# A weight stream in 1 MiB chunks: the last twelve chunks are issued only when the chunk two ahead has landed

## The chip, the cores and the metric

The kernel runs on all 8 cores of one Trainium2 chip. A time is the device time of one launch in microseconds, that of the slowest core; the time of a kernel is the median of its runs. A profile is one execution, recorded on every core; unless a row says otherwise it is that of the slowest core.

## The reference

One decoder layer in float32 for one sequence of 256 positions and width 1024, cut to what matters here:

```python
proj = einsum('bsd,de->bse', x, w_in)              # w_in 1024 x 2560
q, k, v, xr, gr = split(proj)                      # five parts of 512
attn = moba_attention(q, k, v)                     # 8 heads, causal, ALiBi
xr = causal_depthwise_conv(xr, conv_w, conv_b)
lru = rg_lru(xr, ...) * gelu(gr)                   # gated linear recurrence
mix = concat([attn, lru]) @ w_out                  # w_out 1024 x 1024
x = layer_norm(alpha * x + mix, ln1_g, ln1_b)
h = square(relu(x @ w_up + b_up))                  # w_up 1024 x 4096
x = layer_norm(alpha * x + h @ w_down + b_down, ln2_g, ln2_b)   # w_down 4096 x 1024
```

All weights together are 46 MiB. Each core produces 32 of the 256 output positions.

## The kernel before, in words

Every core reads every weight once, so each brings 46 chunks of 1 MiB (128 partitions of 8 KB) from HBM. The chunks are numbered in the order in which TensorE needs them: 0 to 9 `w_in` (the recurrence's input, keys, queries, values, the gate branch), 10 to 13 `w_out`, 14 to 29 `w_up`, 30 to 45 `w_down`. They go into `ring`, 17 slots of 1 MiB; chunk n lies in slot n modulo 17.

SyncE (SP in the profile) issues all of them from one unrolled loop, on one queue. `used(n)` names the semaphore and the count by which TensorE has read chunk n: `up_used` for the chunks of `w_up`, `down_used` for those of `w_dn`. Before it issues chunk n, from 17 on, SP waits for `used(n - 17)`, that is until the slot is free. `arrived(n)` names the semaphore of the slot and the count at which the chunk has landed; a transfer raises it by 16, one for each of the DMA engines that carry a share of it. In the kernel before, TensorE alone waits on `arrived`. The last chunk, 45, is issued as four transfers (half of it, a quarter, and two eighths) with semaphores of their own, `last_in`, so that TensorE can start on its parts.

After the attention and the recurrence TensorE runs the output projection, the first layer norm's small steps, then the up projection: `up(u, k)`, four matmuls for each chunk, 16 chunks. The down projection follows: `down(f)`, four matmuls for each half chunk, f from 0 to 31. Between some of these stand `keep_busy` transposes of the identity (the table `WARM`: three after f = 23, 24, 25, 26 and 29, six after f = 27), whose results nobody reads. After the last `down` come the second layer norm, on VectorE and ScalarE with one small matmul, and the output's transfer, which SP issues at its last step behind a wait for `y_ok`.

Nothing is issued by SP between chunk 45 and the output, and no other engine issues transfers of data.

Of the kernel before, what the change touches and what calls it, by code (L numbers as in the profile page):

```python
# [39 lines left out]
LAST = [(0, QW // 2), (QW // 2, QW * 3 // 4), (QW * 3 // 4, QW)]  # L40
CHUNK = 2048
RING = 17
BLK = 64
WARM = {23: 3, 24: 3, 25: 3, 26: 3, 27: 6, 29: 3}
ALPHA = 2.0 ** 0.25
# [17 lines left out]
def hybrid_layer(nc, xt_d, w_in_d, w_out_d, w_up_d, w_dn_d, gate_d, par_d, rows_d, out_d):  # L63
    with ExitStack() as ctx:
        def sb(name, shape):
            return ctx.enter_context(nc.sbuf_tensor(name, shape, F32))

        def sem(name):
            return ctx.enter_context(nc.semaphore(name))


        ring = sb("ring", [P, RING, CHUNK])
        xt = sb("xt", [P, KT, SEQ])
        xq = sb("xq", [P, QW])
        par = sb("par", [P, N_PAR])

        rows = ring[0:G, RING - 2:, :].rearrange("p r c -> p (r c)")[:, 0:N_ROWS]
        ident = sb("ident", [P, P])
# [40 lines left out]

        slot_in = [sem(f"slot_in{n}") for n in range(RING)]  # L120
        last_in = [sem(f"last_in{n}") for n in range(1 + len(LAST))]
# [31 lines left out]
        def slot(n):  # L153
            return ring[:, n % RING, :]

        def arrived(n):

            return slot_in[n % RING], 16 * (n // RING + 1)

        def used(n):  # L160

            if n < K0:
                return xr_ok, 2 * (n - XR0 + 1)
            if n < Q0:
                return k_ok, 2 * (n - K0 + 1)
            if n < V0:
                return q_ok, 1
            if n < GR0:
                return v_ok, 2
            if n < OUT0:  # L170
                return gr_ok, 1
            if n < UP0:
                return mix_used, n - OUT0 + 1
            if n < DN0:
                return up_used, n - UP0 + 1
            return down_used, n - DN0 + 1
# [4 lines left out]
        @block.sync  # L181
        def _(sy):

            sy.dma_start(slot(0), w_in_d[0]).then_inc(slot_in[0], 16)
            sy.dma_start(xt[:, :, :], xt_d).then_inc(xt_in, 16)
            sy.dma_start(rows, rows_d).then_inc(rows_in, 16)
            sy.dma_start(par[:, :], par_d).then_inc(par_in, 16)
            for n in range(1, N_CHUNKS):
                src = (w_in_d[n] if n < OUT0 else w_out_d[n - OUT0] if n < UP0 else w_up_d[n - UP0] if n < DN0
                       else w_dn_d[n - DN0])  # L190
                if n == RING - 2:
                    sy.wait_ge(spread_ok, N_ROWS // 512)
                if n >= RING:
                    sy.wait_ge(*used(n - RING))
                if n == N_CHUNKS - 1:

                    for h, c in enumerate([slice(0, D)] + [slice(D + G * a, D + G * b) for a, b in LAST]):
                        sy.dma_start(slot(n)[:, c], src[:, c]).then_inc(last_in[h], 16)
                else:
                    sy.dma_start(slot(n), src).then_inc(slot_in[n % RING], 16)  # L200
                if n == 1:
                    sy.dma_start(gate_c, gate_d).then_inc(gate_in, 16)
            sy.wait_ge(y_ok, 1)
            sy.dma_start(out_d, y[:, :]).then_inc(out_done, 16)
            sy.wait_ge(out_done, 16)
# [3 lines left out]
        def _(pool):  # L209
# [23 lines left out]
            for h in range(2):  # L233
                r = slice(h * BLK, (h + 1) * BLK)
                if h == 1:
# [475 lines left out]
def _layouts(inp):  # L711
# [11 lines left out]
        "gates": np.ascontiguousarray(np.stack([np.asarray(inp["w_rg"])[0], np.asarray(inp["w_ig"])[0]])  # L723
                                      .reshape(2, JT, P, BLK).transpose(2, 0, 1, 3)),
        "par": np.ascontiguousarray(np.concatenate(
# [41 lines left out]
```

## Time and profile before

| | us |
|---|---|
| median of 2 runs | 161.0 (160.89 to 161.1) |
| the profiled execution's own time | 162.8 |
| span of its slowest core, 4 | 161.1 |
| spans of its eight cores | 157.6 to 161.1 |
| TensorE busy on core 4 | 121.8 (76%) |
| bytes read from HBM by core 4 | 49.60 MB, 309 GB/s over the span |

The span goes from the first to the last instruction of a core; the profiled execution's own time is 1.7 us longer than its longest span. The executions without a profile took 161.0 us. The profile's times are from the start of the core's own span.

### The profile page before, as it was taken

How to read it: one execution, taken by the hardware profiler on the slowest of the kernel's cores; microseconds unless marked ns; L12 is line 12 of the kernel's file. 1: busy time of each engine (PE TensorE's matmuls, PEld its weight loads, DVE VectorE, ACT ScalarE, POOL GpSimd, SP SyncE). 2: the span in 40 equal slices, each digit the busy share in tenths (PEclk: the TensorE clock that was granted, in tenths of full speed). 3: DMA queues.
4: the chain of work that ended last, by engine and by line, in shares of the span. 5: the costliest groups of instructions: out<-in, count | busy, mean ns of one | idle time of the engine just before them, and what ended most of it. 6: DMA issues, size and time to landing. Idle time of an engine off the chain costs nothing.

```text
span 161.1 us, 2081 instructions; the slowest of 8 cores (157.6 to 161.1 us)
## 1 busy us (share of the span) xinstructions
PE 121.8 (76%) x897; PEld 65.4 (41%) x897; DVE 32.2 (20%) x89; ACT 29.6 (18%) x56; POOL 6.1 (4%) x22
## 2 busy tenths in 40 slices
PE   0019999999999899999769996468825824778970
PEld 0017868478888644466322230013311211222440
DVE  0006039920030486203230030021000000000023
ACT  3000020410599716153110010000100000000000
POOL 7000610000000000000000000000000000000000
PEclk9999999969999999998855998555796595555598
DMA  4999999999999999999999999999999999999500
GB/s 126 267 281 322 337 334 350 360 321 338 358 344 332 350 338 344 350 342 336 350 342 334 293 338 334 317 338 342 315 342 360 342 346 358 319 350 300 199 6 33
DMA packets 7649, 49.87 MB, mean 310 GB/s; under 512 B 980, under 2 KB 1364, under 8 KB 1748
## 3 DMA queue, kind: packets, MB, share of 16 engines
q1 hardware_dynamic: 7640, 49.74, 92.4%
q8 instruction: 7, 0.11, 0.3%
q14 instruction: 2, 0.02, 0.0%
HBM read 49.60 MB, written 0.13 MB: 309 GB/s over the span
## 4 chain that ended last, share of the span: by engine, by line
PE 48%; DMA 45%; SPq 3%; DVE 2%; issue 1%; ACT 0%
DMA ring<-w_dn_dram 21%; PE bank L259 20%; DMA ring<-w_up_dram 17%; PE bank L325 9%; DMA xt<-xt_dram 6%; PE bank L417 4%; PE bank L252 3%; SPq L200 3%; PE bank L305 2%; PE bank L437 2%; PE bank L292 2%; PE bank L372 2%; PE bank L394 1%; PE bank L359 1%; PE bank L339 1%
## 5 line engine op out<-in xcount | busy, mean ns | idle before, releaser
L259 PE MATMUL bank<-xt,ring 128*128 128x256 f32 x128 | 32.6, 419 | 11.3 <-DMA xt<-xt_dram 11.3
L417 PE MATMUL bank<-ring,decay 128*32 128x256 f32 (+2 forms) x272 | 26.6, 528 | 14.0 <-DMA ring<-w_dn_dram 14.0
L259 PEld LDWEIGHTS bank<-xt,ring 128*128 128x128 f32 x128 | 26.9, 213 | 17.2 <-DMA xt<-xt_dram 11.3
L394 PE MATMUL bank<-ring,root 128*32 128x512 f32 x128 | 19.3, 750 | 4.7 <-DMA ring<-w_up_dram 4.2
L417 PEld LDWEIGHTS bank<-ring,decay 128*32 128x32 f32 x272 | 9.0, 140 | 28.3 <-DMA ring<-w_dn_dram 18.7
L325 PE MATMUL bank<-ring,xt 128*128 128x512 f32 x32 | 14.2, 595 | 0.0
L394 PEld LDWEIGHTS bank<-ring,root 128*32 128x32 f32 x128 | 4.0, 127 | 18.0 <-issue 9.0
L680 DVE BATCH_NORM_STATS2 part_stats<-bank 128x6 f32<-128x256 f32 x1 | 0.4, 432 | 46.7 <-PE bank L417 46.7
L325 PEld LDWEIGHTS bank<-ring,xt 128*128 128x128 f32 x32 | 5.9, 191 | 7.1 <-issue 7.1
L534 ACT ACTIVATE dev<-neg_var,eps 128x1 f32<-128x1 f32 x1 | 0.3, 294 | 42.4 <-DVE neg_var L689 42.4
L532 ACT COPY decay<-bank 128x512 f32<-128x512 f32 x2 | 1.2, 585 | 31.2 <-PE bank L401 31.2
L668 DVE TENSOR_TENSOR gate_r<-bank,spread 128x512 f32<-128x512 f32 x2 | 1.4, 691 | 23.6 <-PE bank L394 23.6
L581 DVE SCALAR_TENSOR_TENSOR xc<-xrp,par,xc 128x256 f32<-128x256 f32 x12 | 5.8, 485 | 0.4
L437 PE MATMUL bank<-ident 128*128 128x128 f32 x21 | 5.0, 373 | 0.0
L252 PE MATMUL bank<-ring,spread_w 4*128 4x512 f32 x10 | 4.8, 608 | 0.0
L437 PEld LDWEIGHTS bank<-ident 128*128 128x128 f32 x21 | 3.0, 182 | 4.5 <-issue 4.5
L372 PE MATMUL bank<-ring,cat 128*32 128x256 f32 x64 | 4.4, 437 | 0.0
L305 PE MATMUL bank<-ring,xt 128*32 128x128 f32 x128 | 4.1, 283 | 0.0
L475 ACT COPY xrp<-bank 128x256 f32<-128x256 f32 x4 | 1.5, 372 | 14.2 <-PE bank L259 14.2
L305 PEld LDWEIGHTS bank<-ring,xt 128*32 128x32 f32 x128 | 3.5, 113 | 1.1 <-issue 1.1
L597 DVE TENSOR_TENSOR gate_i<-gate_i,xc 128x1024 f32<-128x1024 f32 x1 | 1.2, 1225 | 13.4 <-ACT gate_i L490 13.4
L292 PE MATMUL bank<-xc,gate_w 128*128 128x256 f32 x16 | 3.6, 379 | 0.0
(129 smaller groups left out, 82.6 us busy)
## 6 DMA issues: line engine op xcount, KB each, us to landing
ring<-w_up_dram SPq DMA_DIRECT2D x16, 1024.0 KB, 26.2
ring<-w_dn_dram SPq DMA_DIRECT2D x15, 1024.0 KB, 33.5
ring<-w_in_dram SPq DMA_DIRECT2D x10, 1024.0 KB, 21.6
ring<-w_out_dram SPq DMA_DIRECT2D x4, 1024.0 KB, 33.7
xt<-xt_dram SPq DMA_DIRECT2D x1, 1024.0 KB, 10.1
ring<-w_dn_dram SPq DMA_DIRECT2D x1, 512.0 KB, 31.9
prob<-gates_dram SPq DMA_DIRECT2D x1, 256.0 KB, 13.2
ring<-w_dn_dram SPq DMA_DIRECT2D x1, 256.0 KB, 31.2
```

The source lines that it names most:

```text
L200: sy.dma_start(slot(n), src).then_inc(slot_in[n % RING], 16)
L252: pe.matmul(bank[2 + n][:, :], spread_w[:, :], rows[:, 512 * n:512 * (n + 1)], start=True, stop=True).then_inc(spread_ok, 1)
L259: i = pe.matmul(dst, w[:, j % 2, k, :], xt[:, k, :], start=k == 0, stop=k == KT - 1)
L292: i = pe.matmul(bank[(0, 1, 6, 7)[j]][:, n * SEQ:(n + 1) * SEQ], gate_w[:, n, j, :], xc[:, j * SEQ:(j + 1) * SEQ], start=True, stop=True)
L305: i = pe.matmul(dst[g * OWN:(g + 1) * OWN, 0:P], xt[:, k, FIRST_OWN:], w[:, k % 4, g * P:(g + 1) * P], start=k == 0, stop=k == KT - 1)
L325: i = pe.matmul(bank[4 + s][:, :], xt[:, k, s * P:(s + 1) * P], w[:, k % 4, :], start=k == 0, stop=k == KT - 1)
L339: i = pe.matmul(bank[2 + n][g * OWN:(g + 1) * OWN, 0:SEQ], qt[:, h, :], kt[:, h // 2, :], start=True, stop=True)
L372: i = pe.matmul(bank[3][g * OWN:(g + 1) * OWN, 0:QW], cat[:, k, :], w[:, n % 2, g * QW:(g + 1) * QW], start=n == 0, stop=n == KT - 1)
L394: i = pe.matmul(bank[4 + u][g * OWN:(g + 1) * OWN, :], x1_t[:, k % 2, (k // 2) * OWN:(k // 2 + 1) * OWN], w[:, g, :], start=k == 0, stop=k ...
L417: i = pe.matmul(bank[1][g * OWN:(g + 1) * OWN, a:c], h_t[:, u, b, g0 * OWN:(g0 + 1) * OWN], w[:, G * a + g * (c - a):G * a + (g + 1) * (c ...
L437: pe.transpose(bank[7][:, 0:P], ident[:, :], ident[:, :])
L581: V.scalar_tensor_tensor(dst, xrp[:, j, t:t + SEQ], par[:, c:c + 1], bias_t[:, j, :] if t == 0 else dst, ALU.mult, ALU.add).then_inc(conv_ ...
```

## The change

From chunk 34 on, SP also waits until chunk n - 2 has landed before it issues chunk n; that is 12 waits, for n from 34 to 45. The wait stands ahead of the wait for the slot. For chunk 45 it stands ahead of all four of its transfers. Chunks 0 to 33 are issued as before.

```diff
@@ -40,6 +40,7 @@
 LAST = [(0, QW // 2), (QW // 2, QW * 3 // 4), (QW * 3 // 4, QW)]
 CHUNK = 2048
 RING = 17
+AHEAD, PACED = 2, 34
 BLK = 64
 WARM = {23: 3, 24: 3, 25: 3, 26: 3, 27: 6, 29: 3}
 ALPHA = 2.0 ** 0.25
@@ -190,6 +191,8 @@
                        else w_dn_d[n - DN0])
                 if n == RING - 2:
                     sy.wait_ge(spread_ok, N_ROWS // 512)
+                if n >= PACED:
+                    sy.wait_ge(*arrived(n - AHEAD))
                 if n >= RING:
                     sy.wait_ge(*used(n - RING))
                 if n == N_CHUNKS - 1:
```

## Rows read from the trace of the kernel before

**Rows 1.** The page: span, GB/s in 40 slices, the data queue (packets, MB, share).

```profile
span 161.1 us, 2081 instructions; the slowest of 8 cores (157.6 to 161.1 us)
...
GB/s 126 267 281 322 337 334 350 360 321 338 358 344 332 350 338 344 350 342 336 350 342 334 293 338 334 317 338 342 315 342 360 342 346 358 319 350 300 199 6 33
...
q1 hardware_dynamic: 7640, 49.74, 92.4%
```

**Rows 2.** Spans and mean granted clock of two cores.

```profile
core 1: 159.8 us, clock 0.842
...
core 4: 161.1 us, clock 0.817
```

**Rows 3.** SP's waits from 80 to 125 us: total, times, longest.

```profile
SPq L200 <- PE bank L394: 19.5, 10, 6.1
```

**Rows 4.** Issues of chunks 32, 33, 34 and 44: instruction ns, start; us to landing.

```profile
L200 SPq DMA_DIRECT2D ring<-w_dn_dram x1: 328/328/328, 86.9 to 86.9; - x1
DMA to landing us min/median/max: 27.6/27.6/27.6
...
L200 SPq DMA_DIRECT2D ring<-w_dn_dram x1: 328/328/328, 88.3 to 88.3; - x1
DMA to landing us min/median/max: 28.9/28.9/28.9
...
L200 SPq DMA_DIRECT2D ring<-w_dn_dram x1: 766/766/766, 89.2 to 89.2; - x1
DMA to landing us min/median/max: 32.3/32.3/32.3
...
L200 SPq DMA_DIRECT2D ring<-w_dn_dram x1: 3863/3863/3863, 117.2 to 117.2; - x1
DMA to landing us min/median/max: 34.6/34.6/34.6
```

**Rows 5.** The same for the last of chunk 45's four transfers.

```profile
L198 SPq DMA_DIRECT2D ring<-w_dn_dram x1: 3337/3337/3337, 131.4 to 131.4; - x1
DMA to landing us min/median/max: 22.9/22.9/22.9
```

**Rows 6.** Stretches: length, busy PE, PEld, DVE, ACT, POOL, clock, DMA share, GB/s.

```profile
114.50:151.80 37.30, 23.34 (x203) 8.24 (x205) 0.00 (x0) 0.58 (x1) 0.00 (x0) 0.64 0.98 334
...
150.00:151.00 1.00, 1.00 (x9) 0.19 (x6) 0.00 (x0) 0.00 (x0) 0.00 (x0) 0.50 0.94 349
151.00:152.00 1.00, 1.00 (x7) 0.54 (x11) 0.00 (x0) 0.00 (x0) 0.00 (x0) 0.50 0.32 112
152.00:153.00 1.00, 1.00 (x11) 0.33 (x4) 0.00 (x0) 0.00 (x0) 0.00 (x0) 0.67 0.07 28
153.00:154.00 1.00, 1.00 (x18) 0.66 (x19) 0.00 (x0) 0.00 (x0) 0.00 (x0) 1.00 0.07 25
```

**Rows 7.** The output: its issue, us to landing, GB/s in 40 slices of 158.9:161.1.

```profile
158.97 0.35 SPq L204 DMA_DIRECT2D out_dram<-y  x1
...
out_dram<-y SPq DMA_DIRECT2D x1, 128.0 KB, 1.7
...
GB/s 0 0 0 0 0 0 0 0 0 0 0 0 0 0 0 0 93 205 298 372 372 317 354 243 112 19 0 0 0 0 0 0 0 0 0 0 0 0 0 0
```

**Rows 8.** The first chunk: its issue, and GB/s in 40 slices of 0.5:6.5.

```profile
0.81 0.38 SPq L184 DMA_DIRECT2D ring<-w_in_dram  x1
...
GB/s 0 0 0 0 0 0 0 0 0 0 0 0 492 55 0 437 218 218 164 437 382 382 328 437 328 437 218 164 437 273 601 218 437 164 328 109 55 55 164 55
```

**Rows 9.** TensorE's last down steps on core 4, in order of time.

```profile
146.13 1.08 PE L417 MATMUL bank<-ring,decay 128*32 128x256 f32 x8 [0.56 <-DMA ring<-w_dn_dram]
...
149.82 1.08 PE L417 MATMUL bank<-ring,decay 128*32 128x256 f32 x8
...
154.96 1.08 PE L417 MATMUL bank<-ring,decay 128*32 128x256 f32 x32
```

**Rows 10.** The same on core 1, its last wait for data.

```profile
151.88 1.07 PE L417 MATMUL bank<-ring,decay 128*32 128x256 f32 x16 [0.21 <-DMA ring<-w_dn_dram]
```

## The prediction

> **What bounds the kernel now.** Read the page's DMA part first. From the second tenth of the span to its last but one the core moves 320 to 360 GB/s without a gap, and the data queue is at work for 92.4% of the time of all 16 engines [rows 1]. Then the stretch in which the change acts. Chunk 32 lands at 86.9 + 27.6 = 114.5, chunk 44 at 117.2 + 34.6 = 151.8, so 12 chunks take 37.3 us, 3.11 each; in that stretch TensorE works for 23.3 us of 37.3 while the DMA engines are busy for 98% at 334 GB/s [rows 4, 6]. The transfers are the bound, and a chunk's wait in the queue costs nothing: chunk 34 is issued at 89.2 and lands 32.3 us later, about ten chunks behind its turn [rows 4].
>
> Third, how the stream ends. The last piece lands at 131.4 + 22.9 = 154.3 [rows 5]. But the rate falls from 349 GB/s to 112 in the microsecond after 151 and is 28 and 25 GB/s after that, with 7% of the engines' time in use, which is one engine of 16 [rows 6]. So one engine is the last by about 3.1 us, and every landing counted above is its landing, since a chunk has landed only when all of its 16 shares have.
>
> Fourth, the end of the chain. On core 4 TensorE last waits for data at 146.13 (chunk 42) and then works without a pause to 156; chunk 45's last part is taken up after 154.96 [rows 9]. Its end goes with the landing of chunk 42, not of the last piece. On core 1 TensorE still waits at 151.88 and the core ends 1.3 us earlier, at 159.8 [rows 2, 10].
>
> **The change part by part.** *Does it bind?* SP has issued chunk 34 at 89.2, and the new wait holds it to 114.5 [rows 4]. It binds for all 12 chunks. In place of about ten chunks in the queue there are at most two. What is queued behind the waiting SP is only the later chunks and, far behind, the output at 158.97 [rows 7]. The 19.5 us that SP waits for TensorE in this stretch [rows 3] are absorbed by the longer wait. Twelve waits on a sequencer that has nothing else to do: 0.
>
> *Can two chunks keep the engines fed?* From the landing of chunk n - 2 to the first bytes of chunk n passes the wake-up and the issue. The trace has no transfer issued into a nearly empty queue while data is wanted, so I bound it. The output is issued at 158.97; its bytes begin at slice 16, 158.9 + 16 x 0.055 = 159.8, so 0.8 us [rows 7]. The first chunk is issued at 0.81, and its bytes begin at slice 12, 0.5 + 12 x 0.15 = 2.3, so 1.5 us [rows 8]. I take 0.9 (the warm one, with 0.1 for the wake-up) and keep 1.5. Meanwhile chunk n - 1 is in work for 3.11 us. The engine that lands last always has its share of n - 1 left and so never runs dry: 0.9 and 1.5 are both below 3.11.
>
> *The engines in front.* One that is ahead of the last by more than 3.11 - 0.9 = 2.2 us runs dry. At chunk 34 the others are ahead by some 3 to 4 us (3.1 at the end [rows 6], where the last engine has already run alone; I add up to 1 for that). They have finished chunk 33, landing 117.2 [rows 4], at 113.2 to 114.1, and get chunk 34 at 115.4: a pause of 1.3 to 2.2 us for 15 of 16 engines, once. After it they lead by only 2.2 us.
>
> *What the pause costs and gives.* The bytes that they don't move were not the bound. The last engine goes on. In the crowd it has 334 / 16 = 20.9 GB/s, alone 25 to 28 [rows 6], so in the pause it gets 0.2 to 0.34 us ahead for each microsecond: 0.3 to 0.7, say 0.5. But it also loses this at the end, where it now runs alone for about 2 us and not 3. So chunks 34 to 44 land 0.5 us earlier and the last piece at about 154.3 as before.
>
> *What is late next.* The 4 transfers of chunk 45 are now issued when chunk 43 has landed, at about 151.8 - 3.1 = 148.7; four issues at the undisturbed 328 ns [rows 4] are done by 150.0, and the bytes of the last are there by 150.9 to 151.5, before chunk 44 is through. Hidden; if chunk 43 should come more than 0.3 us late, the loss is one for one.
>
> *The sum.* Core 4 is tied to chunk 42: -0.5. Core 1, tied to the last piece, 0; it is 1.3 us shorter. Against it stands that an engine that falls back by chance used to cost nothing while it was ahead of the last one, and now its lag counts as soon as it exceeds the 2.2 us: 0 to +0.5, I take +0.3. Profiled execution 162.8 - 0.5 + 0.3 = 162.6; against the median of 161.0 that is 160.8.
>
> The Trainium skill gives a fixed cost of about 2.0 us for a transfer, most of it the receipt of the last write (DMA: Bandwidth & Descriptors, Anatomy of one DMA), for the path issued from GpSimd. The output here needs 1.7 us from issue to landing, bytes included, so this trace shows less. By 2.0 in place of 0.9 the permitted lead would be 1.1 us.
>
> **The rivals.** *Slower: the slowest of 16 sets every chunk.* I took the lag of the last engine for a debt that is paid once. If it arises anew in each chunk (another engine is last each time, or the first bytes come later under load than the idle queue at 158.97 shows), the period becomes half of (gap + lead + an engine's own work). With 0.9, 3.1 and 3.11 it is 3.56, +0.45 for each of 12 chunks, +5.4. With an uncontended share, 65.5 KB at 27 GB/s = 2.43, it is 3.22, +0.11 a chunk, +1.3. With a gap of 1.5 both are 0.3 a chunk higher, up to +9. It decides from a lead of 2.2 us that is rebuilt each time. For it: core 4's lead is above that. Against it: the bytes of the last engine are really outstanding after 152 [rows 6], which is a debt in data and not in receipts. The middle of the first two is +3.4: 164.4.
>
> A rule that speaks for this rival stands in the same page of the Trainium skill, under Latency and other measured facts: HBM's access takes 0.2 us on average and 2 us at high load. No row of this trace shows a first byte under load.
>
> *Faster: freed bandwidth works off the lag.* The stream is shared, so engines that pause give their part to the late one, and to the neighbouring cores. If the debt were paid whenever it arises, all 16 would end together: the tail from 151.8 to 154.3 goes, -2.5 at best, 158.5. For it: 25 to 28 GB/s alone against 20.9. Against it: that gain is a quarter of the time alone, and 15 engines stand still for it.
>
> *It does nothing.* The wait would be passed at once if chunk n - 2 had always landed by the time the slot came free. Chunk 34 is issued 25.3 us before chunk 32 lands, so this is nearly excluded; it would give 161.0.
>
> **How the numbers follow.** Forecast (a pause once, then the same rate), 160.8, own range 159.8 to 162.2: 0.66. Slower rival, 164.4: 0.22. Faster rival, 158.5: 0.10. Nothing, 161.0: 0.02. For 8 in 10 the range takes the forecast whole, the upper side up to the slower rival's middle, and the lower side to just above the faster one's best: 158.8 to 164.6. A measurement of this kernel can tell about 2% from no change, that is 157.8 and 164.2. Slower by over 2%: about 0.7 of the slower rival, 0.15. Faster by over 2%: 0.04. Within: 0.81.
>
> **What would show it.** In the profile after: chunk 34 issued at about 114.5 and landing some 6 us later and not 32; each issue of the last twelve about 3.1 us after the one before, each taking about 0.33 us and not 3 to 4; one dip of the DMA share at 114 to 116 and none after; 334 GB/s up to 150; the tail of one engine 2 us and not 3; core 4's last wait for data at about 145.6. Wrong, if the DMA share stays below 0.95 through the stretch or the issues are over 3.3 us apart (then the slower rival), or if the 15 engines and the last one stop within a microsecond (the faster one).

## The result, and the profile after

| | before | after |
|---|---|---|
| median | 161.41 us (160.63 to 163.01, 10 runs) | 167.51 us (166.52 to 169.68, 11 runs) |
| spans of the eight cores in the profile | 157.6 to 161.1 | 161.2 to 165.4 |

The ratio is 1.0357 (95% interval 1.0317 to 1.0398): the change costs 6.1 us. That is above the range of the forecast.

The page of the changed kernel, core 0 (the slowest), shows where to look; the rows answer to [rows 1]:

```profile
span 165.4 us, 2093 instructions; the slowest of 8 cores (161.2 to 165.4 us)
...
DMA  5999999999999999999999999998998988997910
GB/s 164 283 306 315 337 357 295 359 351 329 349 361 325 345 351 335 325 347 353 335 349 327 311 337 327 347 359 295 240 335 254 277 258 349 275 331 259 232 51 32
```

Up to slice 27, about 112 us, the rate is as before; from there on it is 240 to 349 GB/s where it was 315 to 360. The issues and their landings, as in [rows 4]: all eleven from chunk 34 to 44 first, then chunk 34 (issued at 111.7, when chunk 32 landed) and chunk 44 alone, then the last of chunk 45's four, which answers to [rows 5].

```profile
L203 SPq DMA_DIRECT2D ring<-w_dn_dram x11: 327/328/328, 111.7 to 147.6; - x11
DMA to landing us min/median/max: 5.8/7.0/8.8
...
L203 SPq DMA_DIRECT2D ring<-w_dn_dram x1: 328/328/328, 111.7 to 111.7; - x1
DMA to landing us min/median/max: 5.8/5.8/5.8
...
L203 SPq DMA_DIRECT2D ring<-w_dn_dram x1: 328/328/328, 147.6 to 147.6; - x1
DMA to landing us min/median/max: 6.9/6.9/6.9
...
L201 SPq DMA_DIRECT2D ring<-w_dn_dram x1: 458/458/458, 151.8 to 151.8; - x1
DMA to landing us min/median/max: 7.9/7.9/7.9
```

So the waits bind, and SP loses nothing by itself (328 ns an issue). From the landing of chunk 32 (111.7) to that of chunk 44 (147.6 + 6.9 = 154.5) pass 42.8 us where core 4 needed 37.3 [rows 4]; the last piece lands 5.2 us after that where it was 2.5 [rows 4, 5]. The chain of waits of the same core (start, length, what) is now nothing but a loop through the landings:

```profile
114.96 7.57 DMA ring<-w_dn_dram
122.55 7.05 DMA ring<-w_dn_dram
129.62 6.81 DMA ring<-w_dn_dram
136.44 7.02 DMA ring<-w_dn_dram
143.48 6.77 DMA ring<-w_dn_dram
```

Each step is one issue to its landing, which releases the issue after the next: 7.04 us on average for two chunks, 3.5 a chunk, against 3.11. The stretches of core 0, with the columns of [rows 6], show what the time is made of:

```profile
110.00:112.00 2.00, 2.00 (x16) 0.91 (x8) 0.00 (x0) 0.00 (x0) 0.00 (x0) 0.50 0.99 348
112.00:114.00 2.00, 1.15 (x17) 0.42 (x16) 0.00 (x0) 0.59 (x1) 0.00 (x0) 0.96 0.77 221
...
116.00:118.00 2.00, 0.56 (x16) 0.33 (x16) 0.00 (x0) 0.00 (x0) 0.00 (x0) 1.00 0.68 172
...
120.00:122.00 2.00, 0.00 (x0) 0.00 (x0) 0.00 (x0) 0.00 (x0) 0.00 (x0) 0.50 0.75 295
...
114.96:150.27 35.31, 19.19 (x166) 6.48 (x166) 0.00 (x0) 0.00 (x0) 0.00 (x0) 0.56 0.92 286
```

The DMA share dips again and again and not once; over the whole stretch it is 0.92 at 286 GB/s, against 0.98 at 334 [rows 6]. So the rate falls by more than the share of time in which the engines are at work. GB/s in 40 slices of 0.1 us from 119 to 123 shows one dip of the rate from near, and below it stand the stretch in which it lies and the whole 4 us, with the columns of [rows 6]:

```profile
GB/s 492 164 328 410 164 82 82 164 0 164 0 0 82 0 164 410 328 164 82 655 164 164 901 246 164 901 246 164 901 164 164 573 573 164 492 655 164 410 655 164
...
119.00:120.40 1.40, 0.00 (x0) 0.00 (x0) 0.00 (x0) 0.00 (x0) 0.00 (x0) 0.50 0.99 152
...
119.00:123.00 4.00, 0.42 (x4) 0.20 (x8) 0.00 (x0) 0.00 (x0) 0.00 (x0) 0.50 0.96 299
```

The views book a packet (one row of 8 KB) in the slice in which it starts. From 119.5 to 120.4 few packets start, but the engines are not dry: they are busy for 99% of the 1.4 us, with packets begun at about 119 that take up to 1.8 us each where most take 0.31. So two things cost rate here, engines without work and packets that take longer.

The packet records of the traces tell the two apart. On an engine that has work the next packet starts at the end of the one before, to a few ns; where none does, the engine has run dry. For all eight cores, after the engines' shares of chunks 35 to 43, this happens in 374 of 1152 cases, in the kernel before in 33. It seldom happens to the engine that lands last: in 10 of 72 cases, before in 1. That engine is mostly not the same as in the chunk before: where its packets can be followed without doubt, 57 times for chunks 34 to 43, it is last again in 14 (before, 17 of 49, but there the others have work meanwhile).

The first packet after a dry spell is slow as well, 0.75 us on average from 118 to 148 us, against 0.39 for the others (0.38 in the kernel before). As means of the eight cores in this stretch, the share falls from 1.00 to 0.96 and the rate from 342 to 304 GB/s: some 4% is time without work, and the rest of the 11% is slower packets. Over the whole way from chunk 32 to 44, the first pause included, an engine is without work for 2.8 us, before for 0.15; that is 2.6 of the 4.2 us that the way takes longer, and slower packets are the other 1.6.

For the table below I took, from the landings in the traces, the mean of all eight cores.

| kernel | landing of chunk 32 to 44, us per chunk | chunk 44 to the last piece, us | first to last engine of a chunk (35 to 44), us |
|---|---|---|---|
| before | 3.09 | 2.9 | 3.5 |
| the change | 3.44 | 4.7 | 1.5 |

12 x 0.35 = 4.2 us in the chunks and 1.8 us in the tail make 6.0 us, counted from the landing of chunk 32. That this is so near to the 6.1 us of the medians is in part chance: in the profiled execution of the change chunk 32 lands 0.9 us earlier (112.4 for 113.3), so that the last piece lands 5.0 us later (158.3 for 153.3) and the mean span is 4.9 us longer. The first three of the twelve chunks, which hold the one pause that I had forecast, take 0.6 us more than before (9.9 for 9.3), the other nine 3.6 us (31.4 for 27.8).

### The profile page after: what moved, and what is told of

It is laid out like the page before. It is cut to its first block, busy times and chain, and to the rows that moved or that the text cites. A ratio compares the mean times of both kernels' runs of the same rounds, so it can differ in the third digit from the quotient of the medians.

```text
span 165.4 us, 2093 instructions; the slowest of 8 cores (161.2 to 165.4 us)
## 1 busy us (share of the span) xinstructions
PE 120.1 (73%) x897; PEld 64.9 (39%) x897; DVE 32.2 (19%) x89; ACT 29.6 (18%) x56; POOL 6.1 (4%) x22
## 4 chain that ended last, share of the span: by engine, by line
DMA 49%; PE 44%; DVE 2%; SPq 1%; ACT 1%; issue 1%; DVEq 0%
DMA ring<-w_dn_dram 44%; PE bank L262 20%; PE bank L328 8%; DMA xt<-xt_dram 6%; PE bank L255 3%; PE bank L397 3%; PE bank L308 2%; PE bank L375 2%; PE bank L295 2%; SPq L201 1%; PE bank L362 1%; PE bank L342 1%; ACT root L528 0%; PE bank L461 0%; PE bank L318 0%
## 5 line engine op out<-in xcount | busy, mean ns | idle before, releaser
L262 PE MATMUL bank<-xt,ring 128*128 128x256 f32 x128 | 33.2, 425 | 10.6 <-DMA xt<-xt_dram 10.6
L397 PE MATMUL bank<-ring,root 128*32 128x512 f32 x128 | 17.8, 698 | 5.0 <-DMA ring<-w_up_dram 4.6
L375 PE MATMUL bank<-ring,cat 128*32 128x256 f32 x64 | 3.7, 380 | 0.0
```

The source lines that it names most:

```text
L262: i = pe.matmul(dst, w[:, j % 2, k, :], xt[:, k, :], start=k == 0, stop=k == KT - 1)
L375: i = pe.matmul(bank[3][g * OWN:(g + 1) * OWN, 0:QW], cat[:, k, :], w[:, n % 2, g * QW:(g + 1) * QW], start=n == 0, stop=n == KT - 1)
L397: i = pe.matmul(bank[4 + u][g * OWN:(g + 1) * OWN, :], x1_t[:, k % 2, (k // 2) * OWN:(k // 2 + 1) * OWN], w[:, g, :], start=k == 0, stop=k ...
```

## The experiments

They ran in four groups, each beside the kernel before, which took 164.28 us (e1 to e4), 164.14 (e5 to e8), 164.18 (e9 to e12) and 161.10 (e13 to e15); each group ran on a chip of its own, and the kernel before was profiled only beside the change; each ratio is to the kernel before of its group. The expectations speak of theory A (too little in flight against a loop with a fixed part) and theory B (every chunk held to the slowest of 16 engines).

### How many chunks in flight

```diff
-AHEAD, PACED = 2, 34
+AHEAD, PACED = 3, 34      # e1; 4 in e2, 1 in e3
```

> As the change, but chunks 34 to 45 wait for the chunk three ahead, so three are in flight. Theory A (too little in flight: a fixed time passes between a landing and the next chunk's bytes, and again between last byte and landing; in the change issue to landing took 7.05 us for two chunks). With engines that move an uncontended share in 2.43 us the fixed part is 7.05 - 2 x 2.43 = 2.2 us, and three in flight give (2.2 + 3 x 2.43) / 3 = 3.16 us a chunk against 3.11 unpaced: +0.05 x 12 = 0.6 us, ratio to the kernel before 1.00 to 1.01. Theory B (each chunk costs what its slowest engine costs, however many are in flight, because all 16 are held to the slowest): the lead that is allowed grows by 3.1 us beyond every lead seen, so also 1.00. The two agree here; a ratio still above 1.02 speaks against both and for a cost of the waits themselves.

> Four in flight. Theory A: (2.2 + 4 x 2.43) / 4 = 2.98, below 3.11, so the stream is bound as before: ratio 1.00. Theory B: 1.00. If pacing has a gain of its own (all engines end together) it shows here or nowhere: 0.99 or less.

> One chunk in flight at a time. Theory A: 2.2 + 2.43 = 4.6 us a chunk, 1.5 more than unpaced, 12 to 13 times: +18 to +20 us, ratio 1.12. If instead engines move a share in 3.11 us in the crowd, the fixed part is 7.05 - 6.22 = 0.8 and a chunk takes 3.9 us: +10 us, ratio 1.06. Theory B: the slowest of 16 in each chunk, nothing fixed: the change's 3.5 us plus the gap of 0.9: 4.4 us, ratio 1.10. Between landing and the next chunk's first bytes the rate is zero here, which measures the gap under this load: 0.9 by my prediction, over 2 if latency under load is the cause.

Measured: three in flight 1.0017 (0.9981 to 1.0052), four 1.0011 (0.9987 to 1.0035), one 1.146 (1.137 to 1.155). Landings of chunk 32 to 44 take 3.18, 3.17 and 4.82 us a chunk. So the waits by themselves cost nothing, and pacing has no gain of its own. One in flight costs more than theory A's 1.12. The landings of its chunks on core 1 come 4.7 to 5.9 us after their issues, and the profile of this kernel has the gap that I had only bounded. GB/s in 40 slices of 0.1 us from 136.5 to 140.5:

```profile
GB/s 737 492 82 246 82 0 0 0 0 0 0 0 0 0 0 0 0 0 0 0 410 328 0 0 0 0 164 410 82 0 164 246 573 328 328 573 410 328 573 328
```

And the issue that lies in it, with its time to landing:

```profile
L203 SPq DMA_DIRECT2D ring<-w_dn_dram x1: 328/328/328, 137.6 to 137.6; - x1
DMA to landing us min/median/max: 5.9/5.9/5.9
```

The last packets of the chunk before start by 137.0, and its landing releases the issue only at 137.6. The first packets of the next chunk start at slice 20, 138.5, 0.9 us after the issue, as I had taken. But that is half of the engines; the others start at 139.2, and the packets of 138.5 take 1.0 to 1.3 us each where 0.31 is usual, so that the rate stays up only from slice 31 or so, 139.6. From issue to a steady stream it is 2.0 us, not 0.9. Over the 80 loops of chunks 35 to 44 on the eight cores the first packet starts 1.0 us after the issue, the sixteenth 1.7; these sixteen take 0.77 us each on average, the later ones 0.32, and the landing comes 0.36 us after the last packet's end. This kernel moves 8 packets an engine in 5.0 us; at 0.31 each they are 2.5, so half of the loop is start and landing.

### Release by one engine

```diff
-                if n >= PACED:
-                    sy.wait_ge(*arrived(n - AHEAD))
+                if n >= PACED:
+                    sy.wait_ge(mark_in[n - PACED], 16)
...
+                m = n - PACED + AHEAD
+                if 0 <= m and n < N_CHUNKS - AHEAD:
+                    sy.dma_start(marks[0:1, m:m + 1], par_d[0:1, m:m + 1]).then_inc(mark_in[m], 16)
```

> Two chunks in flight as in the change, but the release is by a transfer of 4 bytes on one engine queued right behind each chunk, so chunk n is issued when one engine is through with n - 2 and not when the last of 16 is. Theory A (fixed gap): one engine is through some 1.2 us before the last (the spread of landings), so the loop of 7.05 is at most that much shorter, less what the 4 bytes take themselves: 6.5 to 7.0 us, ratio 1.02 to 1.035. Theory B (held to the slowest): most of the loss goes, ratio 1.00 to 1.01.

> Control for the mark: the 12 transfers of 4 bytes behind chunks 32 to 43 as before, but no issue waits for them (SP collects them just ahead of the output, when they have long landed). If the marks cost nothing the ratio is 1.000 and the 1.012 of the marked kernel is all pacing; if they cost 0.4% or more, releasing on one engine instead of on the last of 16 takes away nearly the whole loss of the change.

Measured: 1.0117 (1.0048 to 1.0186) with the mark, 0.9991 (0.9966 to 1.0017) for marks that nobody waits for until the end. By the landings in the traces the mark comes 0.99 us before the last share of its chunk on average, and the chunks take 3.27 us each. So a release that is 1 us earlier takes away some two thirds of the loss (1.036 and 1.043 for the change; it was not run on the chip of the mark). Theory A's number was too high here; but A had its own reason for a low one that I overlooked: each loop lacks only 7.05 - 6.22 = 0.8 us, which an earlier release of 1 us would cover. The result fits both theories and says what they share: what matters is when the release comes relative to the work that the engines still have.

### One wait, none at the last chunk, twice as many

```diff
-                if n >= PACED:
+                if n == PACED:                       # e6
+                if PACED <= n < N_CHUNKS - 1:        # e7
-AHEAD, PACED = 2, 34
+AHEAD, PACED = 2, 22                                 # e8
```

> The change itself, unaltered, on the chip of the three kernels below, as their measure. Both theories: ratio 1.036 as before (1.032 to 1.040).

> Only chunk 34 waits until chunk 32 has landed; 35 to 45 are issued as their slots come free, which by then they all are. This is the single pause of my prediction without the eleven that follow. My prediction: the pause is made good, since the engine that lands last goes on meanwhile: ratio 0.998 to 1.002. Theory A (too little in flight, and time in which the engines stand still is never made good because the stream is at its limit before and after): one loop's shortfall, 7.05 - 2 x 3.11 = 0.8 us, ratio 1.003 to 1.006. If the whole loss of the change were in its first pause: 1.03.

> Chunks 34 to 44 wait as in the change, chunk 45 with its four small transfers does not and is issued right behind chunk 44. Theory A: the eleven waits cost 0.34 us each, 3.8 us; chunk 45 comes in one stream with 44. In the profiles, from the landing of chunk 44 to that of the last piece, the mean of eight cores is 3.2 us before and 4.7 after, so its wait costs 1.5 us: ratio 1.036 - 0.009 = 1.025 to 1.028. If the wait of chunk 45 costs no more than any other: 1.033.

> The wait from chunk 22 on instead of 34: 24 waits instead of 12. Theory A: every wait costs the same wherever TensorE stands, because a gap in the stream is never made good: 12 x 0.34 = 4.1 us more than the change, ratio 1.06. If the loss comes about only where TensorE waits for data (the down projection), the waits of 22 to 29, which land while TensorE is still at the output projection or behind, cost nothing: ratio 1.04.

Measured: the change itself 1.0434 (1.036 to 1.051); once 1.0095 (1.0061 to 1.0130); without the wait of chunk 45 1.039 (1.033 to 1.046); 24 waits 1.073 (1.066 to 1.079).

*Once* is the pause of my prediction alone, and it costs 1.6 us and not 0. Here are the spans of its cores 2 and 3, and then the stretches around the pause, three of core 2 and three of core 3, with the columns of [rows 6]:

```profile
core 2: 164.2 us, clock 0.831
core 3: 160.2 us, clock 0.824
```

```profile
114.00:116.00 2.00, 2.00 (x22) 0.77 (x15) 0.00 (x0) 0.00 (x0) 0.00 (x0) 0.57 0.43 180
116.00:118.00 2.00, 1.47 (x20) 0.65 (x19) 0.00 (x0) 0.59 (x1) 0.00 (x0) 1.00 0.06 25
118.00:120.00 2.00, 1.07 (x16) 0.42 (x16) 0.00 (x0) 0.00 (x0) 0.00 (x0) 1.00 0.72 213
...
114.00:116.00 2.00, 0.97 (x16) 0.32 (x16) 0.00 (x0) 0.17 (x1) 0.00 (x0) 1.00 0.78 209
116.00:118.00 2.00, 1.07 (x16) 0.42 (x16) 0.00 (x0) 0.00 (x0) 0.00 (x0) 1.00 1.01 422
118.00:120.00 2.00, 1.07 (x16) 0.42 (x16) 0.00 (x0) 0.00 (x0) 0.00 (x0) 1.00 1.01 422
```

On core 2 one engine works alone for 2 us (share 0.06, 25 GB/s): the picture I had drawn, the last engine going on while 15 wait. In the same 2 us, each core's time taken from its own start, core 3 reads at 422 GB/s, and cores 1 and 7 at 406 and 397; in the kernel before no core goes above 393 in any 2 us between 20 and 148. The four cores at 25 to 66 GB/s (0, 2, 5 and 6) end at 162.7 to 164.2, the other four at 160.1 to 162.1. So bandwidth that one core leaves appears to go to others, as far as the cores' starts lie close together, which their traces do not tell; core 3 ends at 160.2, core 2 at 164.2, and the time is that of the slowest. The Trainium skill says that with both cores of an HBM domain streaming each gets about half, some 358 GB/s (DMA: Bandwidth & Descriptors, Bandwidth). The traces fit this: mostly 315 to 360 GB/s with all cores at work, 422 beside a pause of others; which cores form a domain was not tested.

*24 waits* cost 11.9 us against 7.3 for 12, 0.50 and 0.61 us each. The 11 waits ahead of chunk 33, most of which land while TensorE is at the up projection, cost 4.3 us, 0.39 each, about what a chunk of the change loses (chunk 22 to 32: 36.5 us, against 32.2 in the kernel with one wait). It is the stream that loses, wherever TensorE stands.

*Without the last wait* I had expected 1.025 to 1.028 and was wrong: the tail from chunk 44 to the last piece stays at 4.6 us. In the kernel with one wait it is 3.1, though there the engines are as close together (1.7 us from first to last, 1.6 here). The difference between the two is that in the former chunk 45's four small transfers had long been in the queue. That small transfers need more lead than the 7 us that they have here is a guess; it was not tried.

### The same bytes in smaller steps

```diff
+                elif n >= PACED:
+                    for h in range(2):
+                        if WINDOW:
+                            sy.wait_ge(*half_arrived(2 * n + h - WINDOW))
+                        c = slice(h * CHUNK // 2, (h + 1) * CHUNK // 2)   # e14, e15: r, 64 partitions, in place of c
+                        sy.dma_start(slot(n)[:, c], src[:, c]).then_inc(half_in[n - PACED][h], 16)
```

> No pacing; chunks 34 to 44 are each issued as two transfers of 512 KB (the columns of one half, so rows of 4 KB in place of 8). Control for the next two. Both theories: 1.00; if rows of 4 KB or twice the issues cost something by themselves, it shows here and is taken off the next two.

> The same halves; each is issued when the half four ahead has landed, so 2 MiB are in flight as in the change, released in steps of 512 KB. Theory A (bytes in flight against a loop of fixed length): the same 7.05 us for the same 2 MiB, ratio over the control 1.035. Theory B (the loss comes from holding all engines to the slowest of 16 at each whole chunk, in lumps of one chunk): release twice as often keeps the engines closer together, but no engine may lead by more than before: 1.02 to 1.035. If the count of transfers in flight matters and not their bytes: 1.00, as with four chunks.

> The same halves, each issued when the one five ahead has landed: 2.5 MiB in flight, between the change (2) and three chunks (3, which cost nothing). Theory A: fixed part 2.2 plus 2.5 x 2.43 = 8.3 us for 2.5 chunks, 3.31 each, +0.2 x 12 = 2.4 us over the control, ratio 1.015. Theory B: the allowed lead grows by half a chunk, 1.5 us, which is above the 1.5 us by which the engines of the paced kernels differ: 1.00 to 1.005.

> Three chunks in flight, from chunk 17 on: 29 waits instead of 12. Sharpens the first experiment (1.0017, 0.998 to 1.005). Theory A with its 2.2 us: 0.05 a chunk, +1.4 us, ratio 1.009. Theory B: 1.00. In this kernel chunks 17 to 30 are issued in the attention phase, where the queue was often short before too.

> No pacing; chunks 34 to 44 each as two transfers of 64 partitions, so 512 KB each but rows of 8 KB as in the kernel before. Tells why halves by columns lost 2.3%: if it was the rows of 4 KB, this is 1.00; if it was twice the transfers, 1.02.

> The same halves of 64 partitions, each issued when the one four ahead has landed: 2 MiB in flight, 8 KB rows. Theory A: 1.035 over its control, since only the bytes in flight count against a loop of fixed length; the halves by columns gave 4.6 us over theirs, 1.028. If those 4.6 us came from the 4 KB rows, this one is at 1.01 or less.

| kernel | ratio (95%) | median, us |
|---|---|---|
| e9 halves of 4 KB rows, no pacing | 1.023 (1.015 to 1.031) | 168.99 |
| e10 the same, 2 MiB in flight | 1.050 (1.041 to 1.059) | 173.62 |
| e11 the same, 2.5 MiB in flight | 1.040 (1.034 to 1.046) | 171.39 |
| e12 whole chunks, 3 in flight, 29 waits | 0.9993 (0.9956 to 1.0030) | 164.19 |
| e14 halves of 64 partitions, no pacing | 1.109 (1.101 to 1.117) | 179.54 |
| e15 the same, 2 MiB in flight | 1.126 (1.119 to 1.133) | 182.00 |

Over its control, 2 MiB in flight costs 4.6 us and 2.5 MiB 2.4 us. Theory A gave 5.8 and 2.4, theory B nearly nothing for 2.5 MiB, so B's number missed; the intervals of e9 and e11 leave some 1.7 us of doubt on that difference. Finer release at the same bytes saves little (4.6 against some 6 to 7 us). But the traces do not bear out A's mechanism, a fixed time in which the engines stand still. Here is core 0 from 118 to 148 us, with the columns of [rows 6]: before, the change, then e9, e11 and e10:

```profile
118.00:148.00 30.00, 21.25 (x162) 7.21 (x163) 0.00 (x0) 0.00 (x0) 0.00 (x0) 0.50 1.01 339
...
118.00:148.00 30.00, 15.35 (x131) 5.02 (x127) 0.00 (x0) 0.00 (x0) 0.00 (x0) 0.52 0.95 294
...
118.00:148.00 30.00, 16.20 (x124) 3.05 (x120) 0.00 (x0) 0.00 (x0) 0.00 (x0) 0.53 0.99 299
...
118.00:148.00 30.00, 16.09 (x132) 3.31 (x128) 0.00 (x0) 0.00 (x0) 0.00 (x0) 0.54 0.98 282
...
118.00:148.00 30.00, 15.10 (x128) 3.19 (x128) 0.00 (x0) 0.00 (x0) 0.00 (x0) 0.58 0.96 269
```

As means of the eight cores the halves run at 314 GB/s unpaced, at 297 with 2.5 MiB in flight and at 283 with 2 MiB, with shares of 1.00, 0.99 and 0.98. Of the 10% that e10 loses against e9 only 2 or 3% are time without work; its packets take longer. Why they do with less in flight stays open: neither theory has it, and no run here separates it from the engines' being closer together.

With 29 waits and three in flight the loss that A's fixed part predicts, 1.4 us (1.009), is outside the interval; its chunks take 3.16 us, no more than the 3.17 with four in flight (e2), so three chunks are enough. e15 against e14 (2.5 us, 1.015 where A gave 1.035) decides nothing, since that control is itself far slower.

## Why the prediction was wrong

*What bounds the kernel, and that the wait binds*: right. The stream is the bound, SP held chunk 34 for 25 us, the twelve waits and issues cost SP nothing.

*"A pause once, then the same rate"*: this step failed. The pause came, and the three chunks around it lost 0.6 us; but the nine behind them lost 3.6, where I had put nothing. The step rests on these parts of the working. The engine that lands last does go on, in 62 of 72 cases. But it is mostly another engine the next time, so a lag is not a debt of one engine that is paid once; it arises anew while others stand without work. And I let the others lead by 2.2 us before they run dry, with a gap of 0.9 us; yet the sixteenth engine starts 1.7 us after an issue, and the landing that releases the issue comes 0.36 us after the last packets (e3). By these the permitted lead is 3.11 - 1.7 - 0.36, some 1.0 us, an estimate; the engines of a chunk land 1.5 us apart even when paced, and every third share ends in a dry spell. The term for this, *an engine that falls back by chance*, stood in my sum at +0.3 us for the whole kernel; in its place stand 0.35 us in each of twelve chunks, 4.2 us, of which 2.6 are engines without work. That a packet can take longer with less in flight stood in no term.

I had read the gap from a 128 KB store and from the first slice of the first chunk [rows 7, 8], where an empty slice follows the first packets at 2.3. The page's rate is also less even than I wrote: between the second tenth and the last it goes down to 293 [rows 1].

The price that I had set aside, the 2.0 us for a transfer in the Trainium skill (DMA: Bandwidth & Descriptors, Anatomy of one DMA), for the path issued from GpSimd, is nearer to the 2.5 us beyond its packets that the loop with one chunk takes here (e3) than the row I preferred.

*"What they don't move was not the bound", the pause costs nothing*: wrong, shown by e6. The last engine does go faster alone (25 GB/s for 20.9), but the kernel loses 1.6 us for one pause, and meanwhile other cores read at up to 422 GB/s. The pause is also longer than my 1.3 to 2.2 us: on core 2 the rate is low from about 115 to 118. How much of the 1.6 us is the pause itself can't be said, since the kernel before was not profiled on that chip: from 118 to 148, when nothing waits any more, e6 runs at 322 GB/s with a share of 1.00.

*The engines end together*: the spread did fall, from 3.5 us to 1.5, as predicted in direction. It was worth nothing.

*Chunk 45 is hidden*: wrong. The tail grew from 2.9 us to 4.7, 1.8 of the 6.1 us; its cause is only narrowed down (e7). With it the path moved: I had tied core 4 to chunk 42 [rows 9], but the slowest core now waits for the very last piece:

```profile
159.75 0.32 PE L420 MATMUL bank<-ring,decay 128*32 128x64 f32 x8 [1.44 <-DMA ring<-w_dn_dram]
```

*The slower rival* is what the trace shows, by the prediction's own signs: the share over the stretch is below 0.95 (0.92 on core 0) and the issues are over 3.3 us apart. Its condition, another engine last each time, holds in most chunks. Its form was half of (gap + lead + an engine's own work); with the measured 1.7 + 0.36 for the gap, 1.5 for the lead and 3.11 for the work it gives 3.3 us a chunk, against 3.44, an estimate. Its +5.4 us was close by some luck, with a gap too small and a lead too large, and without the tail. It does not hold for the halves, where the engines hardly run dry. I gave it 0.22 because I trusted a gap measured on an idle queue; both ends of the bound that I kept, 0.8 and 1.5 us, lay below the true one.

## What to carry to other kernels

A stream that is the bound must have enough in flight for the loop from a landing to the next one's data; here 2 MiB lost 0.35 us a chunk, 3 MiB nothing that was measured. Read that loop from the issue to the point where all engines are at work, not to the first bytes. A slice without bytes is not yet an engine without work: set the share beside the rate, as a busy engine can hold one slow packet. A pause in this shared stream was not made good, and the slowest core is what counts.

## What the runs showed that I had not expected

Halves of 64 partitions with the same 8 KB rows lose 11% of the whole kernel, where I had expected nothing or 2%. The stretch from 114 to 150 on core 0 of e14, with the columns of [rows 6]:

```profile
114.00:150.00 36.00, 15.15 (x128) 5.17 (x128) 0.00 (x0) 0.00 (x0) 0.00 (x0) 0.51 1.02 233
```

The engines are busy all the time at 233 GB/s, against 334 [rows 6]. The Trainium skill states that bandwidth depends on how many of 16 ports a transfer's partitions reach, and that partitions 64 apart use different ports (SBUF — State Buffer, Door 1); 64 neighbouring partitions then reach half of them, which fits but was not tested apart. Halves by columns, with rows of 4 KB for 8, ran at 292 GB/s on core 0 with the engines as busy (share 0.99) and cost 2.3%:

```profile
114.00:150.00 36.00, 19.95 (x163) 4.59 (x163) 0.00 (x0) 0.33 (x1) 0.00 (x0) 0.58 0.99 292
```

So the form of the transfers is worth more here than their pacing. The change cost 6.1 us beside one set of runs and 7.3 beside another; the intervals of the two ratios overlap (1.032 to 1.040, 1.036 to 1.051), so no difference is shown.
